# Encoder block on eight cores: the norm of x interleaved with the va projection, staging buffers in pairs, expert weights rewritten in whole rows, router scores in four column groups

### What is the reference?

```python
h = rms_norm(x, norm1_g)
qa, ka, va, qn, kn, vn, ga, gn = split(h @ w_in)       # 768 768 768 512 512 512 1024 1024 columns
qa, ka = rotary(rms_norm(qa)), rotary(rms_norm(ka))    # per head of 64; 12 heads
y_a = dilated_attention(qa, ka, va) @ w_dil_branch     # 3 groups, merged by softmax denominators
qn, kn = rms_norm(qn), rms_norm(kn)                    # 8 heads
y_b = neighbourhood_attention(qn, kn, vn, rpb) @ w_na_branch
x = x + (sigmoid(ga) * y_a + sigmoid(gn) * y_b) @ w_out
h2 = rms_norm(x, norm2_g)
aff = softmax(h2 @ w_router)                           # 16 experts
gates, idx = top_k(aff.T, 512)                         # each expert takes 512 tokens
for e in experts:
    xin = h2[idx[e]]
    y = (silu(xin @ w_gate[e]) * (xin @ w_up[e])) @ w_down[e]
    out[idx[e]] += y * gates[e]
x = x + out
```

### What was edited?

- A and the three va chunks are one loop: in step s TensorE transposes tile s of x and multiplies three (tile, chunk) items of va, of tiles four behind. The norm's square root and reciprocal become Ln and Exp on ScalarE; six x tiles are in flight in place of four. The first part of the constants is loaded alone, and the cosine and sine tables later.
- A staging buffer holds two neighbouring results (128x1024), and each store writes both; there are eight of these, and eight v buffers in place of four.
- The rewriting goes in 240 pieces of 128 whole rows (0.5 MB of float32 each) in place of 60 half-row pieces of 2 MB: one for every two items of B after va, 40 in C, the rest in D. In G a buffer holds a whole matrix, loaded in two halves by rows, and is loaded anew only when the expert before in it has finished with the whole (before: half by half).
- The router's weights are stationary (32 columns, 16 of them zero), with 128 tokens moving; the eight channel blocks go to four column groups of TensorE, ScalarE copies the four partial sums to SBUF, and one more float32 matmul adds and transposes them.

```diff
+C_SUM4 = C_B8 + 128
+C_TOTAL = C_SUM4 + 16
...
-W_SEGS = [('qa', 0, 768), ('ka', 768, 768), ('va', 1536, 768), ('qn', 2304, 512), ('kn', 2816, 512),
+W_SEGS = [('va', 1536, 768), ('qa', 0, 768), ('ka', 768, 768), ('qn', 2304, 512), ('kn', 2816, 512),
...
-    wcv_d = dscr("wcv", [len(PRE), 6, 128, 4096], BF16)
+    wcv_d = dscr("wcv", [len(PRE), 3, 128, 8, D], BF16)
...
+        def expert_piece(x, j):
 
             src = (wg_d, wu_d, wg_d, wu_d, wd_d, wd_d)[j]
             hf = (0, 0, 1, 1, 0, 1)[j]
-            return src[x].rearrange("(c p) f -> p c f", p=128)[:, :, hf * 512:(hf + 1) * 512]
+            return src[x].rearrange("(c p) f -> p c f", p=128)[:, 4 * hf:4 * hf + 4, :]
 
         def convert(e, k):
 
-            e.dma_start(out=wcv_d[k // 6, k % 6].rearrange("p (c f) -> p c f", f=512),
-                        in_=expert_chunk(PRE[k // 6], k % 6)).then_inc(cv_st, 16)
-
-        N_CONV = 6 * len(PRE)
+            n, m, c = k // 24, k % 24 // 8, k % 8
+            e.dma_start(out=wcv_d[n, m, :, c, :], in_=(wg_d, wu_d, wd_d)[m][PRE[n], c * 128:(c + 1) * 128, :]).then_inc(cv_st, 16)
+
+        N_CONV = 24 * len(PRE)
         conv_at = iter(range(N_CONV))
...
+        NSTG, NVST = 8, 8
...
+        vst = sring(esB, "vst", NVST, [128, 4, CW], BF16)
+        psA = pring(esB, "psA", 3, [128, 512], F32)
...
-        xt = sring(esA, "xt", 4, [128, D], F32)
+        xt = sring(esA, "xt", 6, [128, D], F32)
...
-        stg = sring(esB, "stg", NSTG, [128, 512], BF16)
-        vst = sring(esB, "vst", 4, [128, 4, CW], BF16)
+        stg = sring(esB, "stg", NSTG, [128, 1024], BF16)
...
+        for tb in range(8):
+            for ci in range(3):
+                for t in range(4 * tb, 4 * tb + 4):
+                    itemsB.append((len(itemsB), ci, 'v', t, tb))
+        NB1 = len(itemsB)
...
+        def stage(n, tb):
+
+            return stg[npair[n] % NSTG][:, (tb % 2) * 512:(tb % 2) * 512 + 512]
+
+        def stg_free(e, n, tb):
+
+            if tb % 2 == 0 and nst[n] > 1:
+                e.wait_ge(stg_st[npair[n] % NSTG], 16 * (nst[n] - 1))
...
+        def A_norm_act(e, t):
+            k = t % 6
+            e.wait_ge(a_xld[k], 16 * (t // 6 + 1))
+            if t >= 1:
+                e.wait_ge(a_ln, t)
+            e.activation(out=junk[:], in_=xt[k][:], func=AF.Square, accum_out=ss[k][:]).then_inc(a_ss, 1)
+            e.wait_ge(a_ss, t + 1)
+            if t >= 6:
+                e.wait_ge(a_rr, t - 5)
+            e.activation(out=ll[k][:], in_=ss[k][:], func=AF.Ln, scale=1.0 / D, bias=EPS).then_inc(a_ln, 1)
+            e.wait_ge(a_ln, t + 1)
+            if t >= 6:
+                e.wait_ge(a_xn, t - 5)
+            e.activation(out=rr[k][:], in_=ll[k][:], func=AF.Exp, scale=-0.5).then_inc(a_rr, 1)
...
+        def AB_sp(e):
+            e.dma_start(out=cst[:, 0:C_DMASK], in_=cst_d[:, 0:C_DMASK]).then_inc(const_ld, 16)
+            e.dma_start(out=g1[:], in_=g1_d).then_inc(const_ld, 16)
+            e.dma_start(out=gv[:], in_=gv_d).then_inc(const_ld, 16)
+            for t in range(6):
+                load_x(e, t)
+            e.dma_start(out=cst[:, C_DMASK:C_TOTAL], in_=cst_d[:, C_DMASK:C_TOTAL]).then_inc(const2_ld, 16)
+            for s in range(NT + 4):
+                if s + 6 < NT:
+                    load_x(e, s + 6)
+                if s == 20:
+                    e.dma_start(out=cosT[:], in_=cos_d).then_inc(cs_ld, 16)
+                    e.dma_start(out=sinT[:], in_=sin_d).then_inc(cs_ld, 16)
+                for n in va_items(s):
+                    j = itemsB[n][3]
+                    if j % 4 == 3:
+                        B_v_sp(e, n, j)
...
+        def AB_pool(e):
+            for ci in range(4):
+                load_wchunk(e, ci)
...
+                                op0=ALU.mult, op1=ALU.mult).then_inc(a_xn, 1)
+            load_wchunk(e, 4)
+            load_wchunk(e, 5)
+
+        def AB_pe(e):
+            e.wait_ge(cstb_rdy, 1)
+            for s in range(NT + 4):
+                if s < NT:
+                    k = s % 3
+                    e.wait_ge(a_xn, s + 1)
+                    if s >= 2:
+                        e.wait_ge(a_ht, s - 1)
+                    for c in range(8):
+                        ins = e.transpose(tp[s % 2][:, c, :], xn[k][:, c * 128:(c + 1) * 128], ident_b)
+                    ins.then_inc(a_tr, 1)
+                if s >= 4:
+                    e.wait_ge(a_ht, 4 * ((s - 4) // 4 + 1))
+                for n in va_items(s):
+                    B_mm_pe(e, n)
+
 
...
-                    if n == first_of[ci] and ci >= 3:
-                        convert_next(e, 3)
...
+                    if n % 2 == 0:
+
+                        e.wait_ge(b_mm, n + 1)
+                        convert_next(e, 1)
...
+                        B_v_sp(e, n, j)
+                    elif kd == 'g' and tb % 2 == 1:
                         e.wait_ge(b_sig, ng[n])
-                        e.dma_start(out=sgT_d[r0:r0 + 128, tb * 512:(tb + 1) * 512], in_=stg[n % NSTG][:]).then_inc(stg_st[n % NSTG], 16)
...
+        def B_store(e, n, dst, r0, tb):
+
+            k = npair[n] % NSTG
+            e.dma_start(out=dst[r0:r0 + 128, (tb - 1) * 512:(tb + 1) * 512], in_=stg[k][:]).then_inc(stg_st[k], 16)
...
+        def C_pool(e):
+            for w in range(40):
+                e.wait_ge(c_win, w + 4)
+                convert_next(e, 1)
...
+                if h >= 3:
+                    convert_next(e, 6)
+            convert_next(e, N_CONV)
...
-        wr = sbuf(esE, "wr", [128, 8, NE], F32)
+        wr = sbuf(esE, "wr", [128, 8, 32], F32)
...
             for u in range(NU):
+                t = tile_at(u, 32)
+                if t is not None:
+
+                    e.wait_ge(e_lS, t + 1)
+                    e.matmul(lgp[:, t * NE:(t + 1) * NE], lhsT=lS[t % 2][:], rhs=cst[:, C_SUM4:C_SUM4 + 16],
+                             start=True, stop=True).then_inc(e_lg, 1)
                 t = tile_at(u, 30)
                 if t is not None:
+
                     e.wait_ge(e_h2T, 2 * t + 2)
+                    if t >= 1:
+                        e.wait_ge(e_lS, t)
                     for c in range(8):
-                        ins = e.matmul(lgp[:, t * NE:(t + 1) * NE], lhsT=h2T[t % 2][:, c, :], rhs=wr[:, c, :],
-                                       start=(c == 0), stop=(c == 7))
-                    ins.then_inc(e_lg, 1)
+                        g = c % 4
+                        ins = e.matmul(lTp[32 * g:32 * g + 32, 0:128], lhsT=wr[:, c, :], rhs=h2T[t % 2][:, c, :],
+                                       start=(c < 4), stop=(c >= 4))
+                    ins.then_inc(e_lT, 1)
                 t = tile_at(u, 26)
                 if t is not None:
...
             for u in range(NU):
+                t = tile_at(u, 31)
+                if t is not None:
+                    e.wait_ge(e_lT, t + 1)
+                    if t >= 2:
+                        e.wait_ge(e_lg, t - 1)
+                    e.copy(out=lS[t % 2][:], in_=lTp[:, 0:128]).then_inc(e_lS, 1)
...
-        wbg = sring(esG, "wbg", 12, [128, 8, 512], BF16)
+        wgu = sring(esG, "wgu", 4, [128, 8, D], BF16)
+        wdn = sring(esG, "wdn", 2, [128, 8, D], BF16)
...
-            s_ = 6 * (x % 2) + j
+            k_ = x % 2
+            m, hf = (0, 1, 0, 1, 2, 2)[j], (0, 0, 1, 1, 0, 1)[j]
             if x >= 2:
                 if j < 4:
-                    e.wait_ge(g_pu, 8 * (x - 2) + 4 * (j // 2 + 1))
+                    e.wait_ge(g_pu, 8 * (x - 1))
                 else:
-                    e.wait_ge(g_dn, 8 * (x - 2) + 4 * (j - 3))
+                    e.wait_ge(g_dn, 8 * (x - 1))
+            buf = wdn[k_] if j >= 4 else wgu[2 * k_ + j % 2]
+            dst = buf[:, 4 * hf:4 * hf + 4, :]
             if x in PRE:
-                e.dma_start(out=wbg[s_][:].rearrange("p c f -> p (c f)"), in_=wcv_d[PRE.index(x), j]).then_inc(wg_ld[s_ // 2], 16)
+                e.dma_start(out=dst, in_=wcv_d[PRE.index(x), m, :, 4 * hf:4 * hf + 4, :]).then_inc(wg_ld[2 * k_ + j // 4], 16)
             else:
-                e.dma_start(out=wbg[s_][:], in_=expert_chunk(x, j)).then_inc(wc_ld[j // 2], 16)
-
-        def G_loaded(e, x, jp):
-
+                e.dma_start(out=dst, in_=expert_piece(x, j)).then_inc(wc_ld[j // 4], 16)
+
+        def G_loaded(e, x, dn):
+
+            n_ = 32 if dn else 64
             if x in PRE:
-                e.wait_ge(wg_ld[3 * (x % 2) + jp], 32 * len([y for y in PRE if y <= x and y % 2 == x % 2]))
+                e.wait_ge(wg_ld[2 * (x % 2) + dn], n_ * len([y for y in PRE if y <= x and y % 2 == x % 2]))
             else:
-                e.wait_ge(wc_ld[jp], 32 * len([y for y in range(x + 1) if y not in PRE]))
+                e.wait_ge(wc_ld[dn], n_ * len([y for y in range(x + 1) if y not in PRE]))
```

More of the change, by code:

```diff
@@ L219, in build_program @@
         esA.close()
[L220 to L300, removed]
         msps = pring(esB, "msps", 2, [128, 512], F32)
@@ L308, in build_program @@
```

(162 more changed lines are left out.)

95 lines of the change are left out of this document (47 added, 48 removed).

### Where does the old version spend its time?

One profiled execution on the slowest core, in us unless ns is written; L12 is line 12 of the kernel. 1 busy time (PEld: TensorE's weight loads), 2 busy tenths in 40 slices (PEclk: granted clock), 3 DMA queues, 4 the chain that ended last, 5 costly groups with the idle time before them and its releaser, 6 DMA issues.

```text
span 2683.3 us, 43258 instructions; the slowest of 8 cores (2637.8 to 2683.3 us)
## 1 busy us (share of the span) xinstructions
PE 2110.2 (79%) x14841; PEld 1146.8 (43%) x14841; DVE 1016.6 (38%) x1594; ACT 965.9 (36%) x1600; POOL 600.4 (22%) x542
## 2 busy tenths in 40 slices
PE   2688888888798861992488499992299999999997
PEld 1333347334633320551244267772144444444443
DVE  3588861233100000584144366654523232323210
ACT  3566631565132220662366134340023222222221
POOL 3344521101111000001322133312221313132311
PEclk9999999999999985986689699995599999999998
DMA  9426999999999999415531456649066989999993
GB/s 256 119 63 78 140 135 148 144 140 143 148 149 149 146 138 183 128 61 118 111 104 26 119 197 215 214 167 199 26 188 196 174 250 173 250 171 223 213 148 63
DMA packets 269748, 403.20 MB, mean 150 GB/s; under 512 B 15200, under 2 KB 227168, under 8 KB 257760
## 3 DMA queue, kind: packets, MB, share of 16 engines
q0 software_dynamic: 141344, 176.28, 47.8%
q1 hardware_dynamic: 106784, 198.98, 29.8%
q10 hardware_dynamic: 21408, 25.17, 3.2%
HBM read 419.35 MB, written 169.87 MB: 220 GB/s over the span
## 4 chain that ended last, share of the span: by engine, by line
PE 47%; DMA 22%; DVE 12%; issue 8%; ACT 5%; ACTq 3%; POOL 1%; another core or an unknown queue 1%; DVEq 1%; SPq 0%; POOLq 0%
DMA sgT<-sb_stg 9%; PE ps_psG L1510 7%; PE ps_psG L1516 7%; PE ps_psG L1528 7%; DMA vtok<-sb_vst 5%; PE ps_psX L1142 4%; PE ps_psA L409 4%; DVE sb_stg L514 3%; DMA out<-sb_yst,sb_idx_all 3%; ACTq L935 2%; DMA sb_xt<-x 2%; DVE sb_t L509 2%; PE ps_lgp L1119 2%; PE ps_psE L1157 2%; PE ps_psA L405 2%
## 5 line engine op out<-in xcount | busy, mean ns | idle before, releaser
L409 PE MATMUL ps_psA<-sb_hT,sb_wbf 128*128 128x512 bf16 x2304 | 534.7, 381 | 79.1 <-ACT sb_stg L446 27.9
L409 PEld LDWEIGHTS ps_psA<-sb_hT,sb_wbf 128*128 128x128 bf16 x2304 | 216.4, 98 | 363.2 <-issue 137.1
L1510 PE MATMUL ps_psG<-sb_xinT,sb_wbg 128*128 128x512 bf16 x1024 | 243.5, 381 | 2.7 <-ACT sb_yst L1565 2.7
L1516 PE MATMUL ps_psG<-sb_xinT,sb_wbg 128*128 128x512 bf16 x1024 | 242.9, 380 | 0.0
L1593 DVE TENSOR_TENSOR sb_actT<-sb_sa,ps_psG 128x512 bf16<-128x512 f32 x128 | 88.0, 687 | 370.1 <-PE ps_psG L1516 344.8
L1528 PE MATMUL ps_psG<-sb_wbg,sb_actT 128*128 128x512 bf16 x1024 | 223.6, 379 | 1.6 <-DVE sb_actT L1593 1.6
L1553 ACT ACTIVATE sb_sa<-ps_psG 128x512 f32<-128x512 f32 x128 | 76.5, 598 | 338.9 <-PE ps_psG L1510 334.6
L1444 POOL DMA_INDIRECT out<-sb_yst,sb_idx_all x64 | 100.9, 1577 | 396.2 <-issue 283.8
L405 PE MATMUL ps_psA<-sb_wbf,sb_hT 128*128 128x256 bf16 x1280 | 156.1, 286 | 39.6 <-ACT sb_vst L442 36.8
L405 PEld LDWEIGHTS ps_psA<-sb_wbf,sb_hT 128*128 128x128 bf16 x1280 | 129.6, 102 | 66.2 <-issue 45.6
L1516 PEld LDWEIGHTS ps_psG<-sb_xinT,sb_wbg 128*128 128x128 bf16 x1024 | 100.5, 98 | 121.9 <-issue 1.9
(11 more groups left out here) (153 smaller groups left out, 3325.3 us busy)
## 6 DMA issues: line engine op xcount, KB each, us to landing
sb_wbg<-wcv SPq DMA_DIRECT2D x60, 1024.0 KB, 11.3
sb_xt<-x SPq DMA_DIRECT2D x64, 512.0 KB, 5.4
qkT<-sb_stg SPq DMA_DIRECT2D x160, 128.0 KB, 11.1
wcv<-w_gate POOLq DMA_DIRECT2D x20, 1024.0 KB, 46.4
wcv<-w_up POOLq DMA_DIRECT2D x20, 1024.0 KB, 41.2
wcv<-w_down POOLq DMA_DIRECT2D x20, 1024.0 KB, 52.7
sgT<-sb_stg SPq DMA_DIRECT2D x128, 128.0 KB, 15.7
sb_sg<-sgT ACTq DMA_DIRECT2D x8, 2048.0 KB, 11.0
```

Source lines behind the costliest of these rows:

```text
L409: ins = e.matmul(ps[:], lhsT=wb_[:, c, j * 128:(j + 1) * 128], rhs=hT[:, c, tb * 512:(tb + 1) * 512], start=(c == 0), stop=(c == 7))
L1510: ins = e.matmul(pa[:], lhsT=wbg[ga_][:, c, fc * 128:(fc + 1) * 128], rhs=xT[:, c, :], start=(c == 0), stop=(c == 7))
L1516: ins = e.matmul(pu[:], lhsT=wbg[up_][:, c, fc * 128:(fc + 1) * 128], rhs=xT[:, c, :], start=(c == 0), stop=(c == 7))
```

### How fast was the old version?

| | us |
|---|---|
| median of 3 runs | 2683.35 (2680.82 to 2700.19) |
| profiled execution | 2684.86 |
| span of its slowest core (core 7) | 2683.3 |
| TensorE busy | 2110.2 (79%) |
| VectorE, ScalarE, GpSimd busy | 1016.6, 965.9, 600.4 |
| matmuls in the chain that ended last | 47% of the span |
| DMA in that chain | 22% of the span, 9% of it stores of the gates, 5% stores of v |

### What was expected?

Stages run one after the other, each with its own limit: 2683 - 77 (norm and va) - 14 (vn) - 56 (gates) - 28 (router) + 10 (given back) = 2518 us, range 2465 to 2585 us.

### Did it help?

Run time went down by 3.5%.

The changed kernel takes 2590.47 us (median of 4 runs, 2584.23 to 2596.04), the kernel before, run beside it, 2689.66 us. The ratio is 0.965, 95% interval [0.961, 0.969]: about 94 us faster by the ratio and 99 by the two medians, where 165 were forecast; the time lies just above the stated range. Executions in which a die ran at a lower clock are left out of all comparisons here.

A forecast was written before the change was run, and what follows sets the result against it.

The forecast's parts named there:

- The forecast for it: Norm and va: 125 us of TensorE work after some 15 us for the first x tile, 140 in place of 217, 77 saved.
- Router: Router matmuls, 59 us of TensorE over 32 tiles: with four column groups at once about half goes, 28 us saved.
- The step that failed: vn and the gates: deeper rings, longer runs and slower rewriting bring both down to TensorE's time, 14 and 56 us saved.
- the 146.9 us of waiting for gate buffers: Gates: ScalarE waits 146.9 us for staging buffers a store still holds, cited for the gates coming down to TensorE's time.
- slowed by a third: Rewriting beside vn and the gates: 4 MB of weights for 16 items in place of 6, helping both reach TensorE's time.
- longer runs: vn and the gates, whose DMA engines the rewriting loads: longer runs help bring both to TensorE's time, 14 and 56 us saved.
- The allowance of 10 us for what is given back: Rewriting competing with loads at attention stages' starts, and expert weight buffers freed later: 10 us lost in all.

### Why the kernel is faster, and by less than predicted

**What made it faster.** The main cause is the stage of norm and va: 222 to 143 us in the median core, 224 to 145 in the slowest, by far the largest part of what was gained. The forecast for it was 140 us in place of 217, added up from 125 us of TensorE's work and 15 us before the first tile of x. The sum came out, but both of its terms were off, in opposite directions, so that the nearness is luck: on the slowest core TensorE was busy for 109 of the 144.5 us and idle for 35. Of these, 17 were waits for the first normed tiles, 6 waits for the weights of va, and 11 one wait in the middle, where a load of x that was issued just behind the loads of the cosine and sine tables took 20 us.

Nor does all of the gain come from the overlap. With va put back behind the norm, the stage took 180 us: 37 us are the overlap. The other 41 are there without it, some 34 in va and some 8 in the norm itself, which took 94 us in place of 102. In that run no expert weights were rewritten beside va, a store of v landed after 2 us, and TensorE was busy for all of va's 85.5 us; before, the rewriting ran beside it, stores of v landed after 17 us, and va took 115 us in the windows of the slowest core. va also has eight buffers in place of four, and what these would do alone was not tried.

**Router: right.** Forecast 28 us, measured 24: its matmuls fell from 1.86 to 0.93 us a tile, the sum included, in a stage that TensorE bounds. The sixteen instructions that go to four column groups take 0.65 us together. The Trainium skill, page "TensorEngine Tiling (Array Packing)", section "Theoretical Speedup", gives up to fourfold for a dimension of at most 32; the trace agrees that the groups overlap (each instruction takes in 128 columns and has 40 ns of those 0.65 us, 3.2 columns a ns, where the bf16 matmuls of 512 columns in the same stage take 226 ns, 2.3 a ns), but holds no run of the same matmuls in one group.

**The step that failed** is the forecast that vn and the gates "should come down to TensorE's time: 14 and 56 us saved" (15.6 and 58.3 by its own rows). In the median core vn went from 78.1 to 84.6 us and the gates from 238.5 to 247.0; only the slowest core, at 275.5 before, gained in the gates. From slowest core to slowest core the two together gained 18 us in place of 70, most of what the whole fell short by. Three things were wrong in it.

First, the 146.9 us of waiting for gate buffers were ScalarE's time, not TensorE's. ScalarE waited 93 to 155 us so on every core. TensorE, with three PSUM banks between, waited for ScalarE's staging 28 and 33 us on two cores and 2 to 8 us on the other six, which had the gates done in 228 to 246 us already. On the slowest core, and then on core 1:

```profile
PE ps_psA L409 <- ACT sb_stg L446: 27.9, 35, 2.2
```

```profile
PE ps_psA L409 <- ACT sb_stg L446: 8.1, 11, 1.2
```

Second, the rewriting "slowed by a third" holds for stages whose 16 items fill a chunk. An item of vn lasts half as long and a chunk of it has 32, so one piece for every two items is 16 MB of float32 in vn, where before there were 12. That this count cost anything by itself is not shown: with the same 32 pieces at the same places, but written in half rows as before, vn took 64.4 us, 14 less than before.

Third, and this is what made vn longer, longer runs were counted as relief for the DMA engines. The stores of v are packets of 512 bytes. Beside rewriting in packets of 2 KB they got 28 GB/s, beside packets of 1 KB, at the same places, 41, and without rewriting 65; vn took 84.6, 64.4 and 60.5 us. (TensorE's pace asks for 75 GB/s: 262 KB in 3.5 us.) So a longer packet in one queue took time from the short ones in another, while the rewriting gained less (84 GB/s written in place of 72). The Trainium skill, page "DMA: Bandwidth & Descriptors", section "Queues, rings and completion order", says that each DMA engine takes its queues in turn, a packet at a time, a packet there being some 9 to 17 descriptors; the trace fits the turns but not that size, since its packets are single rows, and for each one of the rewriting there were 1.3 of the v stores (beside 2 KB packets, 293 ns each on average) and 1.1 (beside 1 KB, 149 ns). What the gates lost was the backlog of vn: with no rewriting in vn they ran at TensorE's pace, 221.2 us on every core, though the rewriting beside the gates went on.

**What the forecast did not have: 42 us in the dilated attention,** 253 to 211 us in the median core (18 in the slowest). Before, the rewriting had fallen behind: its last pieces landed 88 to 120 us after the projections had ended, and this stage's first loads stood beside them. In the changed kernel those that were issued in the projections landed within 6 to 14 us, and TensorE's wait for the first v shrank. Core 1, before and after:

```profile
PE ps_yo L715 <- DMA sb_Vg<-vtok: 42.2, 1, 42.2
```

```profile
PE ps_yo L790 <- DMA sb_Vg<-vtok: 5.4, 1, 5.4
```

It needs both parts of the change: with half rows the last pieces landed after 48 to 68 us and the stage took 245 us, and with whole rows but all of the rewriting in the projections they landed after 65 to 76 and it took 255. So whole rows give 34 us here, and take 20 in vn and 5 in the gates.

**The allowance of 10 us for what is given back was too small.** It was 40 us on the slowest core. The neighbourhood attention with its start became 17.5 us longer, since pieces of rewriting stood ahead of the next bias load in GpSimd's queue; issued behind the last bias load, they cost 1.2 us. The experts became 23 us longer on the slowest core (8 in the median), since a weight buffer is released only as a whole: the cast loads of an expert then go out right ahead of the scatter of another, which lands after 42 us, and TensorE waits for output buffers, 17.7 us in all where it had waited 2.7. The matmuls lost the rest: right behind such a wait, of 3.9 us, eight of them took 3.06 us in place of 1.89, at a granted clock of 0.59 over these 3 us (so part of them at the lower level, 1.2 GHz), and TensorE's busy time in the stage rose from 706 to 715 us. Half-row buffers with release by halves took 718 to 726 us on all cores, and the same with the late release alone 749 to 753 on four of them.

The parts for the slowest cores: -80 norm and va, -4 projections of q and k, +14 vn, -32 gates, -18 dilated attention, +17 neighbourhood attention, -23 router, +23 experts, -102 us in all before rounding; the two profiled spans, 2683.3 and 2582.7 us, differ by 101.

The rewriting in whole rows, taken with its whole-matrix buffers, is not shown to be a gain as it stands: with half rows and half buffers the kernel took 2571 us (ratio to before 0.958 [0.952, 0.964], against 0.965 [0.961, 0.969]).

Open: why one core of each neighbouring pair (1, 2, 4 and 6) has the long expert stage in the changed kernel and the other does not. It is the one that reaches the stage later, by 17 to 24 us, and so it is in all four pairs of all six kernels here that have the late release; no run tells what links the two. That the wider staging of the gates (pairs, 2 KB stores) is worth anything was not tried alone.

### What carries over to other kernels?

Background DMA has a price wherever it lands: count its bytes for each stage by time, not by items, and look which short-packet stores, loads or scatters share the engines or the queue there. A longer run for the background stream can starve a foreground stream of short packets; price it by what the foreground needs, here 75 GB/s against the 28 that were left. Before a wait is priced, look at whether the engine that bounds the stage waits because of it, and on how many cores: 146.9 us of ScalarE's waiting were 28 of TensorE's. And where a sum comes out right, check its terms as well.

### What did the runs show of the hardware that was not expected?

- A stream of 512-byte stores got 65 GB/s at TensorE's pace with no rewriting, 41 beside 1 KB packets and 28 beside 2 KB packets of another queue, while that other stream wrote 72 and 84 GB/s.
- With stores outstanding, SyncE's issue of the next store itself took up to 22.2 us (median 0.38 us), so later stores of another tensor waited behind it on SyncE, not only in the queue of the DMA:

```profile
L393 SPq DMA_DIRECT2D vtok<-sb_vst x40: 359/377/22188, 31.1 to 678.8; - x40
```

(the changed kernel, duration min/median/max in ns, first and last start in us)
